# A two-layer diffusion backbone: the opening reordered, modulation sums moved into the norm between the layers, half of the last x rows moved behind the last products

**Profile.** How to read it: one execution, slowest core, us unless ns; L and a number is a source line. 1 busy time by engine, 2 the same in 40 slices (tenths; PEclk the granted TensorE clock), 3 DMA queues, 4 the chain that set the end, 5 groups by cost and what they waited for, 6 DMA issues and landing times.

```text
span 1778.4 us, 25983 instructions
## 1 busy us (share of the span) xinstructions
PE 1695.4 (95%) x9746; PEld 1458.5 (82%) x9746; DVE 1149.0 (65%) x1478; ACT 836.6 (47%) x1101; POOL 23.1 (1%) x46
## 2 busy tenths in 40 slices
PE   5999899999999999999989899997999999999998
PEld 3888678888877887888879779996888888888887
DVE  3646446344425773476456666654898988898886
ACT  4423544222225332222343454334777777777774
POOL 0000000000000000000000000000000000000000
PEclk9899999999999999999989999996999999999999
DMA  8555203333224663486234305544898998998994
GB/s 311 204 213 178 84 1 95 95 95 95 95 71 121 195 184 90 116 290 206 76 105 133 99 16 165 166 136 139 303 362 320 352 340 318 350 338 321 348 334 167
DMA packets 209205, 339.17 MB, mean 191 GB/s; under 512 B 13760, under 2 KB 152536, under 8 KB 202976
## 3 DMA queue, kind: packets, MB, share of 16 engines
q1 hardware_dynamic: 201424, 295.24, 48.6%
q0 software_dynamic: 5920, 42.47, 6.5%
q10 hardware_dynamic: 1776, 0.27, 0.1%
HBM read 336.89 MB, written 1.05 MB: 190 GB/s over the span
## 4 chain that ended last, share of the span: by engine, by line
PE 92%; DVE 4%; ACT 3%; issue 1%; DMA 0%; SPq 0%; DVEq 0%; ACTq 0%
PE psA L612 69%; PE psB L612 19%; PE psB L749 1%; DVE wlo L1545 1%; ACT whi L1231 1%; PE psA L1092 1%; ACT L1231 1%; DVE tmp L1545 1%; PE psB L1069 0%; DMA xrows<-ctx 0%; PE psA L670 0%; DVE hf L1645 0%; ACT expT L1231 0%; PE psB L703 0%; DVE mix L1545 0%
## 5 line engine op out<-in xcount | busy, mean ns | idle before, releaser
L1231 ACT ACTIVATE whi<-raw 128x1024 fp32r<-128x1024 f32 x212 | 212.9, 1052 | 603.7 <-PE psA L612 552.5
L1545 DVE TENSOR_TENSOR wlo<-raw,whi 128x1024 fp32r<-128x1024 f32 x212 | 250.0, 1222 | 308.7 <-ACT whi L1231 307.9
L1545 DVE TENSOR_TENSOR elo<-eraw,ehi 128x896 fp32r<-128x896 f32 (+2 forms) x384 | 396.0, 1086 | 52.9 <-ACT ehi L1231 52.3
L1231 ACT ACTIVATE ehi<-eraw 128x896 fp32r<-128x896 f32 (+2 forms) x384 | 342.5, 945 | 120.3 <-PE psA L612 67.7
L612 PE MATMUL psA<-hhi,whi 128*128 128x512 f32 (+1 forms) x864 | 311.1, 360 | 4.9 <-DVE hlo L1659 2.9
L612 PE MATMUL psA<-hlo,whi 128*128 128x512 f32 (+1 forms) x864 | 310.0, 359 | 0.0
L612 PE MATMUL psA<-hhi,wlo 128*128 128x512 f32 (+1 forms) x864 | 309.8, 359 | 0.0
L612 PE MATMUL psA<-ehi,ghi 128*128 128x512 f32 (+1 forms) x512 | 188.2, 368 | 2.4 <-issue 2.4
L612 PE MATMUL psA<-elo,ghi 128*128 128x512 f32 (+1 forms) x512 | 188.5, 368 | 0.0
L612 PEld LDWEIGHTS psA<-hhi,whi 128*128 128x128 f32 x864 | 163.8, 190 | 29.9 <-issue 3.2
L612 PE MATMUL psA<-ehi,glo 128*128 128x512 f32 (+1 forms) x512 | 188.1, 367 | 0.0
(11 more groups left out here) (265 smaller groups left out, 2477.3 us busy)
## 6 DMA issues: line engine op xcount, KB each, us to landing
eraw<-moe_w SPq DMA_DIRECT2D x256, 448.0 KB, 5.1
raw<-w_in SPq DMA_DIRECT2D x104, 512.0 KB, 4.6
eraw<-moe_w SPq DMA_DIRECT2D x96, 512.0 KB, 5.5
raw<-ffn_w SPq DMA_DIRECT2D x60, 512.0 KB, 4.2
modffn<-w_mod POOLq DMA_DIRECT2D x24, 1024.0 KB, 5.1
modmix<-w_mod POOLq DMA_DIRECT2D x16, 1024.0 KB, 6.4
modfirst<-w_mod SPq DMA_DIRECT2D x8, 1024.0 KB, 16.7
raw<-w_branch SPq DMA_DIRECT2D x16, 512.0 KB, 4.5
```

The lines of the kernel that those rows point to most:

```text
L1231: return nc.scalar.activation(out, in_, func, **k)
L1545: return V.tensor_tensor(out, a, b, op)
```

**Starting point.**

| | before |
|---|---|
| time, median of 3 runs | 1781.48 us (1781.48 to 1782.78) |
| profiled execution: time, span | 1780.29 us, 1778.4 us |
| TensorE busy | 1695.4 us (95%) |
| VectorE, ScalarE busy | 1149.0 us (65%), 836.6 us (47%) |
| chain that ended last, by engine | PE 92%, DVE 4%, ACT 3%, issue 1% |
| granted clock, 19 to 36, 36 to 45, 45 to 51, 51 to 56, 56 to 62 us | 1.00, 0.67, 0.50, 0.50, 0.98 |
| granted clock, 905 to 915, 915 to 925 us (norm between the layers) | 0.90, 0.59 |
| granted clock, 1755 to 1768, 1768 to 1774 us (end) | 1.00, 0.72 |

**Task.**

```python
def reference(x, c, ctx, c_ctx, w_mod, b_mod, g_norm1, ...):
    silu_c = jax.nn.silu(c)
    silu_cc = jax.nn.silu(c_ctx)[None, :]
    for layer in range(DEPTH):                       # DEPTH = 2
        need_ctx = layer < DEPTH - 1
        mod_l = (silu_c @ w_mod[layer] + b_mod[layer])[:, None, :]      # 1024 x 6144 per layer
        mod_c = (silu_cc @ w_mod[layer] + b_mod[layer])[:, None, :]
        sh1_l, sc1_l, g1_l, sh2_l, sc2_l, g2_l = jnp.split(mod_l, 6, axis=-1)
        ...
        h_l = rms_norm(x, g_norm1[layer]) * (1.0 + sc1_l) + sh1_l
        h_c = rms_norm(ctx, g_norm1[layer]) * (1.0 + sc1_c) + sh1_c
        m_c, m_l = token_mixers(h_c, h_l, w_in[layer], ..., ret_decay[layer], ...)
        x = x + g1_l * m_l
        h_l = rms_norm(x, g_norm2[layer]) * (1.0 + sc2_l) + sh2_l
        x = x + g2_l * channel_mixer(h_l, layer, ...)                   # layer 0: SwiGLU, layer 1: experts
        ...                                                             # ctx likewise while need_ctx
    return x

# in the retention mixer: a decay table per head and direction
decay_in = jnp.where(mask[None], jnp.exp(log_gamma[:, None, None] * jnp.where(mask, rel, 0.0)[None]), 0.0)
```

**Change tried.** Opening: VectorE starts the logarithms of the decays before it copies x; ScalarE makes the first four decay tables before the squares and one more after each of the squares 1 to 4, with four slots for tables in `tmp` in place of two (so the squares of the norm between the layers, k == 2, change places with `sqr`); on TensorE the mean squares run one chunk ahead of the modulation products, and 1/rms is spread before the last modulation product, hence ahead of the turned rows. Norm between the layers: the two reductions of `modsum` that stood ahead of the second half's down products now stand behind them, and their rows are copied in that norm and behind unit 0 and turned behind units 0 and 1 of layer 1. End: chunks 4 to 7 of the last x rows go behind the last down product. Context lines far from the edits are left out.

```diff
@@ -586,6 +586,9 @@
 
+        def decay_slot(n):
+            return tmp[:].rearrange("p a (b d n) -> p (a b) d n", b=2, d=2)[:, n % 4]
+
         class Steps:
@@ -658,7 +661,7 @@
 
-                    last = mm(psB[:, 0, b:b + 1], sqr[:, slot, b * P:(b + 1) * P], ones[:, 0:1],
+                    last = mm(psB[:, 0, b:b + 1], (tmp if k == 2 else sqr)[:, slot, b * P:(b + 1) * P], ones[:, 0:1],
                               first and b == 0, final and b == T // P - 1)
@@ -669,19 +672,23 @@
                 last.then_inc(x_turned, 1)
+            def norm(k, T):
+
+                pe.wait_ge(spread_ready, k + 1)
+                for b in range(T // P):
+                    last = mm(psB[:, 1, b * P:(b + 1) * P], stat[:, 0, b:b + 1].broadcast_to([P, P]), ident[:])
+                last.then_inc(rinv_spread, 1)
+
+            mean_square(0, 0, 0, TOK, True, False)
             for k in range(KC):
-                mean_square(0, k, k % 2, TOK, k == 0, k == KC - 1)
+                if k < KC - 1:
+                    mean_square(0, k + 1, (k + 1) % 2, TOK, False, k == KC - 2)
+                else:
+                    norm(0, TOK)
                 pe.wait_ge(mod_landed[k], 16)
...
             turn_rows(0, 0, psB[:, 3])
-
-            def norm(k, T):
-
-                pe.wait_ge(spread_ready, k + 1)
-                for b in range(T // P):
-                    last = mm(psB[:, 1, b * P:(b + 1) * P], stat[:, 0, b:b + 1].broadcast_to([P, P]), ident[:])
-                last.then_inc(rinv_spread, 1)
 
@@ -895,17 +902,19 @@
                             mean_square(2, i * 2 + (s - 1), 1 - s, TOK, first, False)
-                        if beside and s == 1 and i in ((3,), (1, 2))[k]:
-                            turn_rows(MOD_BLOCKS + k + (i - 1 if k else 0), 1, psB[:, 1])
-
+                        if beside and k == 0 and (i, s) == (3, 1):
+                            turn_rows(MOD_BLOCKS, 1, psB[:, 1])
+
+                if beside and k == 0:
+                    pe.wait_ge(mod_summed, sums_through(KC - 1))
+                    mod_reduce(2, [(modsum[0], 0), (modsum[1], 1)])
                 if beside:
-                    pe.wait_ge(mod_summed, sums_through(KC - 1) if k == 0 else sums_through(2 * KC - 1))
-                    mod_reduce(2, [(modsum[0], 0), (modsum[1], 1)] if k == 0 else [(modsum[0], 0)])
+                    for i in range(KC // 2):
+                        down_pair(i, k == 1 and i == 0)
                     if k:
                         pe.wait_ge(mod_summed, sums_through(FFN_PIECES - 1))
-                        mod_reduce(3, [(modsum[1], 0)])
-                    for i in range(KC // 2):
-                        down_pair(i, k == 1 and i == 0)
+                        for n in range(2):
+                            mod_reduce(2 + n, [(modsum[n], 0)])
                 else:
@@ -914,7 +923,7 @@
                     mean_square(2 * l, KC - 1, 1, TOK, False, True)
-                norm(2 * l, TOK)
+                    norm(2 * l, TOK)
 
@@ -947,6 +956,8 @@
                         mod_unit(x)
+                    if l and u < 2:
+                        turn_rows(MOD_BLOCKS + 1 + u, 1, psB[:, 1])
                     if l == 0 and u == 5:
@@ -1091,6 +1102,13 @@
                         last.then_inc(eup_turned, 1)
+
+                    def x_rows(half):
+
+                        pe.wait_ge(x_final, KC)
+                        for c in range(4 * half, 4 * half + 4):
+                            for b in range(LBLK):
+                                mm(psA[:, 2 * b + half, (c % 4) * P:(c % 4 + 1) * P], xT[:, c, b * P:(b + 1) * P], ident[:], c % 4 == 0, False)
 
@@ -1160,11 +1178,7 @@
                             if j == 5 and final:
-                                for c in range(KC):
-                                    pe.wait_ge(x_final, c + 1)
-                                    for b in range(LBLK):
-                                        mm(psA[:, 2 * b + c // 4, (c % 4) * P:(c % 4 + 1) * P], xT[:, c, b * P:(b + 1) * P], ident[:],
-                                           c % 4 == 0, False)
+                                x_rows(0)
 
@@ -1175,6 +1189,7 @@
                         gathered_expert(NEXP - 1)
+                        x_rows(1)
                         pe.wait_ge(sca_ready, NEXP)
@@ -1255,11 +1270,7 @@
                 x = xT[:, c, 0:T] if isinstance(c, int) else xT[:, ds(c, 1), 0:T].rearrange("p o n -> p (o n)")
-                f(sqr[:, slot, 0:T], x, ACT.Square).then_inc(squares, 1)
-
-            for c in range(KC):
-                act.wait_ge(x_placed, c + 1)
-                square(0, c, c % 2, TOK, c < 2)
+                f((tmp if k == 2 else sqr)[:, slot, 0:T], x, ACT.Square).then_inc(squares, 1)
 
@@ -1269,15 +1280,22 @@
             last.then_inc(lg_steps, 1)
-            for l in range(DEPTH):
-                for hd in range(NH):
-                    n = l * NH + hd
-                    if n >= 2:
-                        act.wait_ge(decay_used, n - 1)
-                    for d in range(2):
-                        col = (l * 2 + d) * NH + hd
-                        last = f(tmp[:, n % 2, d * P:(d + 1) * P], rel[:, d, :], ACT.Exp, scale=lgx[:, 2, col:col + 1])
-                    last.then_inc(decay_exp, 1)
+            def decay_exps(n):
+                l, hd = divmod(n, NH)
+                if n >= 4:
+                    act.wait_ge(decay_used, n - 3)
+                for d in range(2):
+                    col = (l * 2 + d) * NH + hd
+                    last = f(decay_slot(n)[:, d], rel[:, d, :], ACT.Exp, scale=lgx[:, 2, col:col + 1])
+                last.then_inc(decay_exp, 1)
+
+            for n in range(4):
+                decay_exps(n)
+            for c in range(KC):
+                act.wait_ge(x_placed, c + 1)
+                square(0, c, c % 2, TOK, c < 2)
+                if 1 <= c <= 4:
+                    decay_exps(c + 3)
 
@@ -1595,9 +1613,6 @@
 
-            for c in range(KC):
-                dve.wait_ge(x_turned, c + 1)
-                V.tensor_copy(xT[:, c, :], psA[:, c % 4, :]).then_inc(x_placed, 1)
             dve.wait_ge(lg_landed, loaded(lg_landed))
@@ -1605,12 +1620,15 @@
 
+            for c in range(KC):
+                dve.wait_ge(x_turned, c + 1)
+                V.tensor_copy(xT[:, c, :], psA[:, c % 4, :]).then_inc(x_placed, 1)
             for n in range(DEPTH * NH):
...
                 dve.wait_ge(decay_exp, n + 1)
-                step(tt(tmp[:, n % 2, 0:2 * P].rearrange("p (d n) -> p d n", d=2), tmp[:, n % 2, 0:2 * P].rearrange("p (d n) -> p d n", d=2),
-                        rel[:, 2:4, :], ALU.mult))
-                tt(decay[:, l, hd, :], tmp[:, n % 2, 0:P], tmp[:, n % 2, P:2 * P], ALU.add).then_inc(decay_used, 1)
+                x = decay_slot(n)
+                step(tt(x, x, rel[:, 2:4, :], ALU.mult))
+                tt(decay[:, l, hd, :], x[:, 0], x[:, 1], ALU.add).then_inc(decay_used, 1)
             dve.wait_ge(lg_steps, 2)
@@ -1914,6 +1932,8 @@
                     next_lo(first_mix[1] - 1, 1)
+                    dve.wait_ge(mod_used, 4)
+                    copy_rows(1, psB[:, 2])
                 if l == 0:
@@ -1923,6 +1943,10 @@
                         add_bias(1, psB[:, 3])
+                    if l and u < 2:
+                        add_bias(MOD_BLOCKS + 1 + u, psB[:, 1])
+                    if l and u == 0:
+                        copy_rows(1, psB[:, 3])
                     if u in (AFTER_V, AFTER_W, AFTER_G, AFTER_R):
@@ -2017,26 +2041,22 @@
                         ups(k, chunks, T, first_part[k])
-                        def down_pair(i, final, turn):
+                        def down_pair(i, final):
                             for s in range(2):
...
                                     next_lo(n, s)
-                                if turn is not None and s == 0:
-                                    dve.wait_ge(mod_used, turn - 1)
-                                    copy_rows(1, psB[:, 2 + turn - MOD_BLOCKS - k])
-                                elif turn is not None:
-                                    add_bias(turn, psB[:, 1])
-
-                        if k == 0:
-                            with dve.Fori(0, KC // 2 - 1) as i:
-                                down_pair(i, False, None)
-                            down_pair(KC // 2 - 1, True, MOD_BLOCKS)
-                        else:
-                            for i in range(KC // 2):
-                                down_pair(i, i == KC // 2 - 1, MOD_BLOCKS + i if i in (1, 2) else None)
+                                if final and k == 0 and s == 0:
+                                    dve.wait_ge(mod_used, 2)
+                                    copy_rows(1, psB[:, 2])
+                                elif final and k == 0:
+                                    add_bias(MOD_BLOCKS, psB[:, 1])
+
+                        with dve.Fori(0, KC // 2 - 1) as i:
+                            down_pair(i, False)
```

(13 more changed lines are left out.)

**Outcome.** New time over old: 0.9969, so close to no change.

| | before | after |
|---|---|---|
| median of 14 runs each | 1780.95 us (1778.97 to 1785.39) | 1777.03 us (1769.98 to 1779.36) |
| ratio of the times | | 0.9969, 95% interval 0.9957 to 0.9980 |
| profiled execution: time, span | 1780.29 us, 1778.4 us | 1773.82 us, 1771.9 us |

What follows compares the result with a forecast made beforehand. TensorE was taken as the bound, busy 95% of the span, with wins only where it idles: opening 7, norm between layers 0.6, end 1.8 and 0.8, sum 10.2 us, from 1781.5 to 1771.3; 8 in 10 between 1767 and 1776.

Steps and rivals of the forecast that it cites:

- the opening's 7 us: Opening: with decay tables under the arriving w_mod, the first product of unit 0 starts near 44.3 us, not 51.15; 7 us won.
- the spread of 1/rms: Opening: standing ahead of the last modulation product, it and that product's 1.91 us delay the modulation's end to about 37.5 us.
- The slow stretch that the forecast did expect, on unit 0: Opening: granted clock of 0.50, seen from 51 to 56 us before, expected again after the change, only earlier.
- The rest of the chain: Opening, behind the modulation: copy 0.66 us, split of the first weights 2.35, then 3.6 to unit 0's first product.
- 1.6 us won by the two reductions: Norm between layers: two sums of about 1.06 us each fall into a 0.85 wait; root about 0.5 later; 1.6 won.
- about 1 lost by a wait for the copied rows: Layer 1, between units 0 and 1: the first turned row now waits for a copy; about 1 us lost.
- 0.6 net: Norm between layers: 1.6 us won less about 1 lost, a net gain of 0.6 us.
- 1.8 us for the x rows: End: half of 3.73 us moves from ahead of the last down products into the idle 2.40 before the scatter; 1.8 won.
- 0.8 for the clock: End: with the gap filled, the clock may hold on the scatter products, worth up to 1.7 us; half counted, 0.8.
- The strongest way to the other side: Rival: ScalarE's tables hold back squares and row turns stall layer 1; 1781.5 us; chance of a time within 0.2%, 0.06.
- The other half of it: Rival's second part, layer 1: row turns stall both first units, so the norm between the layers costs as much.

**Why the prediction had the direction right and the gain too large.**

**The main cause.** The forecast was 10.2 us off 1781.5, to 1771.3; measured were 5.5 us (ratio 0.9969, 0.9957 to 0.9980). Taken off 1781.5 they give 1776.0, the upper edge of the forecast range of 1767 to 1776, and the median of 1777.03 us lies above it. That the time came to the edge of the range is luck, for the largest term was wrong. The step that failed is the opening's 7 us, worked out with the modulation at full clock. The opening does start its first big product (unit 0) sooner: 46.23 us in place of 51.15, for the decay tables no longer stand between the modulation and the norm. But the new order puts the whole modulation on the path, and in five of the six traces whose mean squares are products of one column TensorE drops to half speed on just these products. With the opening's part of the change alone the kernel took 0.9997 (0.9988 to 1.0007) of the time of before: nothing, against 7 us forecast. With that same opening and its mean squares made as products of 512 columns, in place of 1, it took 0.9965 (0.9952 to 0.9978), 6.2 us less than before, though a reciprocal on 512 columns then held the sums 2.4 us, more than the spread that it replaced (1.2 to 1.9); and in its trace the half-speed stretch began at 38.3 us, behind the last modulation product. So in the traces the opening's gain at unit 0 is decided by where that stretch falls. That the typical execution lost its 7 us in this way follows from these two times, and from no trace of it: the one traced execution of the opening alone had unit 0 5.1 us sooner, ended 4.0 us sooner, and was the second fastest of eleven.

**How the forecast missed it.** I took the end of the modulation, 35.6 us, from one trace, in which the granted clock happened to be 1.00 until 39.1 us. In the other five openings with mean squares of one column it fell at 23.3 to 31.7 us. Under the old order (decay tables behind the modulation) this costs little (unit 0 starts between 50.1 and 52.3 us whenever the modulation ends, from 35.6 to 40.8), since the sums wait for the decay tables anyway. Under the new order each late microsecond of the modulation delays unit 0 by as much: it ended at 39.8 us and unit 0 started at 46.2; it ended at 44.3 and unit 0 started at 50.8, which is where the old order starts it. In the trace of the change, four rows at half speed (1.80, 1.87, 1.93 and 1.92 us where 1.06, 1.05, 1.06 and 1.16 stand at full) cost 3.2 us; the forecast had priced the last of them, the spread of 1/rms, at half speed (1.91) already, so 2.4 of these are beyond it, and unit 0 (46.2) came 1.9 us later than forecast (44.3). The slow stretch that the forecast did expect, on unit 0, came too, from 45.3 to 52.1 us; the one on the modulation was the one it lacked. The rest of the chain, copy 0.69, split 2.35, 3.4 from there to the first product, was sized right.

The Trainium skill, "TensorE: Matmul & The Clock Gate", section "What's actually happening", says that the gate passes half or all of the clock by how busy the array has lately been, and that half speed is the default state which activity lifts. The traces agree on the two levels (0.50 and 1.00), and on a fall behind idle time: in three openings it came at 38.0 to 39.1 us, with TensorE idle since 35.6 to 35.8. They add that the clock can also fall while the rows follow each other without a gap: in the trace with the end changed alone it fell at 28.5 us, on mean squares of 1 column and modulation products with 32 weight columns, and the profile has TensorE busy for 17.00 of the 17.00 us from 19 to 36.

**The spread ahead of the last modulation product.** I counted 1.91 us of delay for it; the trace of the change has 1.92, at half speed (1.16 at full). With the spread put behind that product again, and the rest of the change kept, the kernel took 0.9957 (0.9945 to 0.9970) of before, 2.1 us better than the change at the point, with intervals that overlap; so this is likely but not shown.

**The norm between the layers.** Forecast: 1.6 us won by the two reductions of the modulation sums in the wait for the last squares, about 1 lost by a wait for the copied rows between units 0 and 1 of layer 1, 0.6 net. In the trace of the change the reductions take 1.92 us in that wait, and the lead grows by 3.4 us up to the first product of layer 1, for the turned rows have left the stretch ahead of it as well. Unit 1 has lost 1.1 us of it: TensorE waits 1.90 for the copied rows where it waited 1.30 before, and then turns them. A half-speed stretch on unit 1 takes most of the rest, and 0.4 us is left at 937 us, where the trace of this part alone, without such a stretch, has 1.9. With this part alone the kernel took 0.9993 (0.9984 to 1.0001), 1.2 us with an uncertainty as large as the effect. The forecast lies inside.

**The end.** Forecast: 1.8 us for the x rows that fill the wait and 0.8 for the clock. Both parts were seen: the scatter products start 0.23 us apart and not 0.43, so all eight end 1.4 us further ahead, where I had counted half of 1.7. But a term was left out: the last output store is issued 0.8 us after its copy and lands 1.0 us more slowly, so that the span ends 5.9 us after the last copy in place of 4.1. The issue is the surer part: with the x rows in their old place the last store took from 3.6 to 4.3 us to land in five traces, and 4.6 or 4.7 in the three with the new place. With this part alone the kernel took 0.9990 (0.9981 to 0.9999), 1.8 us less and not 2.6.

**What stays open.** The three parts alone give 0.5, 1.2 and 1.8 us, 3.5 together, where the whole gives 5.5; the intervals (1.6 to 2.1 us either way for each) allow both. Each kernel has one trace, so that the slower of the timed executions had an earlier half-speed stretch in the opening is inferred from their lower mean clock (0.970 against 0.976) and not seen row by row. The kernel before shows the same two clocks (0.970 to 0.975) and 9.0 us between its fastest and slowest of 29, though in three traces the clock moved its unit 0 by no more than 2.2 us; so part of such differences arises elsewhere, and the wide mean squares have only two traces. The strongest way to the other side that I named, ScalarE holding the squares back, did not come: one wait of 0.47 us for a square is all there is. The other half of it, that the turned rows stall the first units of layer 1, came in part, as the longer wait ahead of unit 1 (1.90 in place of 1.30).

**What to carry to other kernels.**

Before work is taken out from under a wait, look at how much the hidden side varies from one execution to the next: here a slack of 9 us also hid some 4 of 5 us of slow clock, and once the slack is gone the slow clock is on the path. Where a stretch of TensorE is thin (one column, or 32 weight columns) and on the path, price it at half speed as well, or give the same sums to fewer, wider products. Two traces are worth more than one when the clock moves.

**What the runs showed of the hardware.**

- TensorE fell to half speed while it was busy in every row, on products of one column and on groups with 32 weight columns: at 28.5, 30.0, 31.4 and 31.7 us in four openings, at 23.3 in a fifth. In two openings with mean squares of 512 columns it stayed at 1.00 until 38.0 and 38.3 us, with TensorE idle since the last modulation product (35.7 and 35.8); but so it did until 39.1 us in one of six with mean squares of one column. Two traces are few; the time agrees, which is 6.2 us below before with the wide products and the same with the narrow ones.
- The mean squares as one product of 512 columns take as long as those of one column, 1.13 us against 1.05, and need no spread.
- A reciprocal of 128 x 512 took 3.36 us on VectorE where a copy of the same size took 0.69, 4.9 times as long (the reciprocal wrote to psB, the copy read from it). The Trainium skill, "VectorE: DVE Perf Modes", section "First, the fixed hardware budget", says that the reciprocal is an iterative divide with a repeat count of 8, which fits the direction of this number.
- The last of the four output stores of 256 KB landed 3.6 to 4.3 us after its issue in the five traces with the x rows in one piece ahead of the last down products (3.7 in the kernel before), and 4.6 to 4.7 us in the three traces in which the rows were ready sooner one after another.
